# Hybrid mLSTM and HGRN2 layer on eight cores: conv sigmoid one group later, projection units reordered, recurrence inputs in two buffers, first tile begun with V

## The chip, the cores and the metric

The kernel runs on all eight cores of one Trainium2 chip. Each core works alone on its own streams: one prompt stream of 2048 frames and two running streams of 32 frames. The metric is device time in microseconds of the slowest core; lower is better.

## The reference, cut to what matters

One layer of width 2048 in bf16-tolerant arithmetic. A normalised input is projected to many columns; q and k of the first mixer go through a causal convolution of width four and a SiLU; two recurrences run over the stream; their outputs are gated and merged, and an MLP with hidden width 8192 follows.

```python
h = _rmsnorm(x, g_mix)
proj = h @ w_in
qk_pre, v_m, o_m, if_pre, f_h, i_h, q_h, g_h, gate_a, gate_b = jnp.split(proj, pts, axis=-1)
qk = jax.nn.silu(_causal_conv(qk_pad, w_conv, b_conv))        # conv of four taps over time
hm, C1, n1, m1 = _mlstm_chunkwise(q_m, k_m, vm, ig, lf_m, C0, n0, m0)
hm = _rmsnorm(hm, g_mnorm).reshape(B, T, D_M) * jax.nn.sigmoid(o_m)
oh, S1 = _hgrn2_chunkwise(qh, k_h, vh, lf_h, S0)
oh = _rmsnorm(oh.reshape(B, T, D_H), g_hnorm) * jax.nn.silu(g_h)
u = jax.nn.sigmoid(gate_a) * (hm @ w_branch_a) + jax.nn.sigmoid(gate_b) * (oh @ w_branch_b)
x = x + u @ w_out
x = x + jnp.square(jax.nn.relu(_rmsnorm(x, g_ffn) @ w_ff1)) @ w_ff2
```

## The kernel before, in words

**Tiles and units.** The prompt is cut into four tiles of 512 frames (tile 0 to 3); the 64 frames of the running streams form one more, small tile that goes along with tile 3 (the sample). All weights are cut into 64 units of 16 x 128 by 512 columns. A unit is two halves of 2 MB in HBM, cast to bf16 on the way into one of six half slots by DMAs that GpSimd issues (`ws_take`, line 328): a half is asked for as soon as its slot has been read. The list `order` fixes the sequence of all 256 units. For a 512-frame tile a unit is four groups of 16 matmuls, each group one PSUM bank; banks 0 to 3 take turns (`nbank`), so TensorE may be four groups ahead of whoever empties them. Banks 4 to 7 belong to the norms and recurrences.

**Phases of a tile.** `p12` (line 426) computes twelve units of projections in the order of `P12U` (line 318): K, K, Q, Q, V, V, QH, QH, IH, IH, FH, FH. Results go through three staging slots in buffer `aa` to DRAM scratch (`kS`, `qS`, `vS`, `qhS`, `iS`, `fS`), by DMAs that SP issues. After the second V come the two small gate products (`wif`, 32 matmuls) and their store `gS`. `p3` computes gates and merges the branches, `tm_units` the output projection, `ff` the MLP. While tile t is in `ff`, the recurrences of tile t+1 run beside it. Tile 0 differs: its recurrence runs beside its own last units, the norm of tile 1 and the first ten units of tile 1. After that come `p3`, the output projection, tile 1's last two units (FH) and `ff` of tile 0. For tiles 2 and 3 `p12` follows the output projection of the tile before, and the second norm of that tile (`norm2`, four blocks) runs beside its first groups.

**Work beside work.** Norms and recurrences are generators. `tick()` is called after each group of 16 matmuls and pulls the first generator `rate` steps further (1 a group, 1.5 in tile 1's ten units); a step is everything up to the next `yield`. The recurrence of a tile (`rec_p`, line 746) has 4 steps for the gates (`rm_gates`), 8 for each of four mLSTM blocks (`rm_block`), 11 for each of four HGRN2 blocks (`rh_block`): 80 in all. Instructions of one engine run in the order in which they were emitted, so a step's matmuls stand in TensorE's queue between two groups.

**Conv.** For a K or Q unit each group is copied from PSUM by ScalarE into a padded buffer, VectorE puts three frames of history before it and saves the last three, ScalarE multiplies by the last tap and adds the bias, VectorE adds the other three taps, ScalarE takes the sigmoid and VectorE multiplies into the staging slot. Two sets of buffers (pad, acc, sg, 6208 bytes apart) take turns; the first group of a unit uses the second set.

**Dependencies** are tracked in pages of 256 bytes (`PAGE`, `View.p`): an instruction waits for whatever last wrote or read a page that it touches, also where its own bytes are others.

**Recurrence inputs.** `rm_load` (line 570) and `rh_load` (line 659) issue three loads on SP for one block. There is one set of buffers: kin, qin, vin at 0 to 6144 in buffer `rr`, qh, iin, fin at 6144 to 14336. `rec_p` runs the gates, loads block 0, and then emits each block and after it the load of the next. The HGRN2 block writes its own output over its input fin and reads it again at its end.

**Start.** Tile 0's norm (`norm1`, line 409) has two x buffers: two blocks of 128 frames are loaded, and a buffer is loaded again once its block is through. Constants are copied and states zeroed on VectorE between the first and second block. The first unit is K, and its first group needs all four blocks. The weights for six halves are asked for at the outset.

## Time and profile before

| | us |
|---|---|
| three runs, median | 5147.76 |
| three runs, lowest and highest | 4794.28, 5405.52 |
| the profiled execution, its own time | 4794.18 |
| its span, slowest core (core 2) | 4792.8 |
| spans of the eight cores | 4759.9 to 4792.8 |
| TensorE busy on core 2 | 4115.4 (86%) |
| VectorE, ScalarE busy | 1396.7 (29%), 1294.5 (27%) |

All rows below are of core 2 in the profiled execution; positions are microseconds from the start of the span. PE is TensorE, DVE VectorE, ACT ScalarE, POOL GpSimd, SP the engine that issues the other DMAs. L292 is the helper for matmuls, L300 that for transposes, L261, L264, L267, L270, L274, L278 those for activation, copy on ScalarE, copy on VectorE, tensor_tensor, tensor_scalar and scalar_tensor_tensor; the names of the tiles tell which step it is (uh or rr and aa in the conv). A number in square brackets is the idle time of the engine before the instruction, with what ended it.

### The profile page before, as it was taken

To read this page: it belongs to the slowest core of one execution; us is meant where nothing else is said; L and a number is where in the kernel's file an instruction comes from. 1 tells how busy PE (TensorE), PEld (TensorE's weight loads), DVE (VectorE), ACT (ScalarE), POOL (GpSimd) and SP (SyncE) were. 2 spreads that over 40 slices of the span, in tenths; PEclk is the share of its full clock that TensorE was granted. 3 is DMA by queue.
4 is the path that set the end of the run, shared out by engine and by line. 5 is a ranking of instruction groups with operands and counts; after the bars stand their busy time and mean duration, and the time that the engine had idled before them with its cause. 6 is when DMAs were issued, how large, how long until landed. Compare 5 with 4: busy or idle time off the path is not lost.

```text
span 4792.8 us, 60034 instructions; the slowest of 8 cores (4759.9 to 4792.8 us)
## 1 busy us (share of the span) xinstructions
PE 4115.4 (86%) x22402; PEld 1970.0 (41%) x22402; DVE 1396.7 (29%) x2545; ACT 1294.5 (27%) x2496; POOL 275.1 (6%) x517
## 2 busy tenths in 40 slices
PE   4854379988999898798989898588998899989999
PEld 2322134434444343344444344244444445444444
DVE  4214442223441223503441213520353232211112
ACT  2324431123441111313441111422343321031112
POOL 0000000000000000000000000000000000000000
PEclk9976689999999999899999999789999999999999
DMA  7652259876777896697878897457677788656665
GB/s 139 126 121 73 57 114 180 163 152 128 146 147 146 184 166 144 127 178 124 147 137 152 175 170 153 83 121 148 141 144 154 150 179 157 124 114 127 127 127 116
DMA packets 132646, 666.13 MB, mean 139 GB/s; under 512 B 16032, under 2 KB 46120, under 8 KB 59336
## 3 DMA queue, kind: packets, MB, share of 16 engines
q0 software_dynamic: 73872, 536.94, 62.8%
q1 hardware_dynamic: 58488, 125.35, 7.8%
q8 instruction: 183, 3.00, 0.3%
q14 instruction: 103, 0.84, 0.1%
HBM read 1146.69 MB, written 52.45 MB: 250 GB/s over the span
## 4 chain that ended last, share of the span: by engine, by line
PE 68%; DMA 11%; DVE 9%; ACT 7%; issue 4%; DVEq 0%; ACTq 0%; SPq 0%; POOL 0%; POOLq 0%
PE psb L292 66%; DMA wslot<-wu 4%; ACT rr L261 4%; DVE rr L278 2%; DMA rr<-fS 2%; DMA rr<-qS 1%; DVE uh L278 1%; DVE rr L270 1%; PE psb L300 1%; ACT L261 1%; DMA xt<-xp 1%; ACT uh L261 1%; DMA rr<-gS 1%; DVE rr L274 1%; DMA fS<-aa 1%
## 5 line engine op out<-in xcount | busy, mean ns | idle before, releaser
L292 PE MATMUL psb<-uh,wslot 128*128 128x512 bf16 x4096 | 920.0, 384 | 8.2 <-ACT aa L261 4.9
L292 PE MATMUL psb<-wslot,aa 128*128 128x512 bf16 x4096 | 910.5, 382 | 15.4 <-ACT aa L261 14.9
L292 PE MATMUL psb<-ht,wslot 128*128 128x512 bf16 x3840 | 878.1, 391 | 50.3 <-DMA wslot<-wu 19.1
L292 PEld LDWEIGHTS psb<-wslot,aa 128*128 128x128 bf16 x4096 | 397.7, 98 | 494.1 <-issue 38.0
L292 PEld LDWEIGHTS psb<-uh,wslot 128*128 128x128 bf16 x4096 | 399.6, 99 | 485.0 <-issue 35.0
L292 PEld LDWEIGHTS psb<-ht,wslot 128*128 128x128 bf16 x3840 | 381.7, 100 | 524.3 <-issue 106.9
L270 DVE TENSOR_TENSOR xt<-psb,xt 128x512 f32<-128x512 f32 x320 | 221.2, 691 | 1077.9 <-PE psb L292 1077.9
L104 POOL DMA_DIRECT2D wslot<-wu x512 | 274.3, 540 | 4454.5 <-PE psb L292 4034.1
L261 ACT ACTIVATE rq<-psb 128x512 f32<-128x512 f32 (+1 forms) x320 | 166.7, 521 | 765.3 <-PE psb L292 754.9
L292 PE MATMUL psb<-xt,wslot 128*128 128x512 bf16 x1280 | 292.4, 391 | 13.7 <-ACT uh L264 11.9
L261 ACT ACTIVATE rr<-rr 128x512 f32<-128x512 f32 (+9 forms) x338 | 184.9, 550 | 397.0 <-DVE rr L270 114.2
L292 PE MATMUL psb<-rr 128*128 128x128 bf16 (+7 forms) x776 | 108.9, 238 | 196.3 <-DVE rr L270 108.6
L261 ACT ACTIVATE aa<-psb 128x512 f32<-128x512 f32 x160 | 95.5, 597 | 644.9 <-PE psb L292 618.3
L300 PE MATMUL psb<-ident_b,rr 128*128 128x128 bf16 (+3 forms) x912 | 82.4, 241 | 196.4 <-DVE rr L274 67.5
L292 PE MATMUL psb<-wslot,uh 128*128 128x512 bf16 x1024 | 230.9, 384 | 22.9 <-DVE uh L270 18.3
L270 DVE TENSOR_TENSOR rr<-psb,aa 128x512 f32<-128x512 f32 x128 | 88.6, 692 | 550.2 <-PE psb L292 550.0
L292 PE MATMUL psb<-hg,wslot 128*128 128x512 bf16 x1024 | 223.6, 379 | 0.0
L292 PEld LDWEIGHTS psb<-xt,wslot 128*128 128x128 bf16 x1280 | 127.1, 100 | 174.1 <-issue 34.8
L292 PE MATMUL psb<-wslot,ht 128*128 128x512 bf16 x768 | 175.9, 391 | 12.7 <-ACT rr L264 10.8
L261 ACT ACTIVATE rr<-xt 128x2048 bf16<-128x2048 f32 x36 | 68.6, 1907 | 386.2 <-DVE xt L270 243.4
L261 ACT ACTIVATE aa<-rq 128x512 bf16<-128x512 f32 x256 | 161.1, 629 | 33.8 <-DMA fS<-aa 8.1
L292 PEld LDWEIGHTS psb<-rr 128*128 128x128 bf16 (+4 forms) x776 | 68.7, 102 | 246.6 <-issue 225.6
(160 smaller groups left out, 2882.9 us busy)
## 6 DMA issues: line engine op xcount, KB each, us to landing
wslot<-wu POOLq DMA_DIRECT2D x512, 1024.0 KB, 12.7
xt<-xp SPq DMA_DIRECT2D x24, 1024.0 KB, 35.3
yp<-xt SPq DMA_DIRECT2D x16, 1024.0 KB, 19.9
fS<-aa SPq DMA_DIRECT2D x16, 512.0 KB, 11.5
rr<-fS SPq DMA_DIRECT2D x16, 512.0 KB, 5.5
rr<-xp SPq DMA_DIRECT2D x8, 1024.0 KB, 13.7
kS<-aa SPq DMA_DIRECT2D x8, 512.0 KB, 10.6
qS<-aa SPq DMA_DIRECT2D x8, 512.0 KB, 12.0
```

What stands on the lines that cost most here:

```text
L104: ins = self.eng[q].dma_start(out=out, in_=in_)
L261: return S.op("act", lambda: act_e.activation(out=out, in_=in_, func=func, **kw), reads, writes)
L270: return S.op("dve", lambda: dve_e.tensor_tensor(out=out, in0=in0, in1=in1, op=op), reads, writes)
L274: return S.op("dve", lambda: dve_e.tensor_scalar(out=out, in0=in0, scalar1=s1, scalar2=None, op0=op0), reads, writes)
L278: return S.op("dve", lambda: dve_e.scalar_tensor_tensor(out=out, in0=in0, scalar=scalar, in1=in1, op0=op0, op1=op1), reads, writes)
L292: ins = pe_e.matmul(out, lhsT=l, rhs=r, start=(i == 0), stop=(i == n - 1))
L300: ins = pe_e.transpose(out=out, in_=in_, identity=ident)
```

## The change

1. `P12U` becomes V, K, V, K, QH, Q, QH, Q, IH, IH, FH, FH. The gate products and the start of tile 0's recurrence follow the second Q, the eighth unit, in place of the second V, the sixth.
2. In the conv the sigmoid and the last product of a group are emitted after the three taps of the next group (`late`); those of a unit's last group at the unit's end.
3. The recurrence inputs get two sets of buffers, at 0 and 8192 in `rr`, that alternate by block. The load of block b+1 is emitted ahead of block b, the load of the first HGRN2 block ahead of the last mLSTM block where its data are ready, and the load of the first mLSTM block ahead of the gates. `rexp` moves to 6144.
4. The mLSTM block's normalisation is written without the reciprocal: two VectorE operations fewer net.
5. Tile 0 begins with V, frame block by frame block: the four x blocks have four buffers and are loaded at once, the norm of blocks 0 and 1 precedes V's first block, that of block b+1 precedes V's block b, and the constants and part of the memsets follow. The states are zeroed by a generator of 8 steps. The weights from the third half on wait until the fourth x block has landed.

```diff
-    P12U = [("K", 0), ("K", 1), ("Q", 0), ("Q", 1), ("V", 0), ("V", 1), ("QH", 0), ("QH", 1), ("IH", 0), ("IH", 1), ("FH", 0), ("FH", 1)]
+    P12U = [("V", 0), ("K", 0), ("V", 1), ("K", 1), ("QH", 0), ("Q", 0), ("QH", 1), ("Q", 1), ("IH", 0), ("IH", 1), ("FH", 0), ("FH", 1)]
...
+            if h == 2:
+                S._deps("pool", ws["gate"], ())
...
-    def p12(ctxs, lo, hi, cvbuf, cvoff):
+    def p12(ctxs, lo, hi, cvbuf, cvoff, pre=None):
...
+                    late = []
...
-                            ACT(sg[:], acc[:], AF.Sigmoid, acc.p(), sg.p())
-                            sp_ = lambda v: v[:].rearrange("p a b -> p (a b)").rearrange("p (a b) -> p a b", a=NB)
-                            STT(dst, sp_(acc), 1.0 if kind == "Q" else 1.0 / 16.0, sp_(sg), ALU.mult, ALU.mult, acc.p() + sg.p(), st.p())
+
+                            def fin(acc=acc, sg=sg, dst=dst):
+                                ACT(sg[:], acc[:], AF.Sigmoid, acc.p(), sg.p())
+                                sp_ = lambda v: v[:].rearrange("p a b -> p (a b)").rearrange("p (a b) -> p a b", a=NB)
+                                STT(dst, sp_(acc), 1.0 if kind == "Q" else 1.0 / 16.0, sp_(sg), ALU.mult, ALU.mult, acc.p() + sg.p(), st.p())
+                            if late:
+                                late.pop()()
+                            late.append(fin)
                         if p:
                             tick()
+                    if late:
+                        late.pop()()
...
+                        if pre is not None and (kind, u) == P12U[0]:
+                            pre(b)
...
-            if (kind, u) == ("V", 1):
+            if (kind, u) == ("Q", 1):
...
-    R_KIN, R_QIN, R_VIN, R_QH, R_IH, R_F = 0, 2048, 4096, 6144, 8192, 10240
+    R_KIN = 0
+    rm_in = lambda b, LB: (b_rr.v((b % 2) * 8192, BF16, 8, LB), b_rr.v((b % 2) * 8192 + 2048, BF16, 8, LB), b_rr.v((b % 2) * 8192 + 4096, BF16, 1024))
+    def rh_in(b, LB):
+        o = ((b + (LB == 32)) % 2) * 8192
+        return b_rr.v(o, BF16, 8, LB), b_rr.v(o + 2048, BF16, 1024), b_rr.v(o + 4096, F32, 8, LB)
+
...
-        rexp = b_rr.v(R_KIN, F32, 4, 4)
+        rexp = b_rr.v(6144, F32, 4, 4)
...
+        kin, qin, vin = rm_in(b, LB)
+        S.dma("sp", f"kin{b % 2}", kin[:].rearrange("p c l -> p (c l)"), T["kS"][b].rearrange("p c l -> p (c l)"), DR("K", tid, 0) + DR("K", tid, 1), kin.p())
+        S.dma("sp", f"qin{b % 2}", qin[:].rearrange("p c l -> p (c l)"), T["qS"][b].rearrange("p c l -> p (c l)"), DR("Q", tid, 0) + DR("Q", tid, 1), qin.p())
+        S.dma("sp", f"vin{b % 2}", vin[0:LB, :], T["vS"][b * LB:(b + 1) * LB, :], DR("V", tid, 0) + DR("V", tid, 1), vin.p())
...
-        S.op("dve", lambda: dve_e.reciprocal(out=sm[l, 1, :], in_=sm[l, 0, :]), r_sm, r_sm)
...
+        TT(sm[l, 1, :], sm[l, 0, :], sm[l, 0, :], ALU.mult, r_sm, r_sm)
         yield
-        TT(sm[l, 3, :], sm[l, 1, :], sm[l, 1, :], ALU.mult, r_sm, r_sm)
-        TT(sm[l, 3, :], sm[l, 3, :], den_sb[l, 0:4], ALU.mult, r_sm + den_sb.p(), r_sm)
-        ACT(sm[l, 3, :], sm[l, 3, :], AF.Ln, r_sm + eps_t.p(), r_sm, scale=1.0 / 256.0, bias=eps_t[l, :])
-        ACT(sm[l, 4, :], sm[l, 3, :], AF.Exp, r_sm, r_sm, scale=-0.5)
-        TT(sm[l, 5, :], sm[l, 4, :], sm[l, 1, :], ALU.mult, r_sm, r_sm)
+        STT(sm[l, 1, :], sm[l, 1, :], 256.0 * EPS, den_sb[l, 0:4], ALU.mult, ALU.add, r_sm + den_sb.p(), r_sm)
+        ACT(sm[l, 2, :], sm[l, 1, :], AF.Ln, r_sm, r_sm, scale=1.0 / 256.0)
+        ACT(sm[l, 5, :], sm[l, 2, :], AF.Exp, r_sm, r_sm, scale=-0.5)
...
+        qh, iin, fin = rh_in(b, LB)
+        S.dma("sp", f"qhin{b % 2}", qh[:].rearrange("p c l -> p (c l)"), T["qhS"][b].rearrange("p c l -> p (c l)"), DR("QH", tid, 0) + DR("QH", tid, 1), qh.p())
...
     def rec_p(T):
+        rm_load(T, 0)
         yield from rm_gates(T)
-        rm_load(T, 0)
         for b in range(T["NB"]):
-            yield from rm_block(T, b)
             if b + 1 < T["NB"]:
                 rm_load(T, b + 1)
+            elif T.get("rh_ok"):
+                rh_load(T, 0)
+            ok = T.get("rh_ok")
+            yield from rm_block(T, b)
         while not T.get("rh_ok"):
             yield
-        rh_load(T, 0)
+        if not ok:
+            rh_load(T, 0)
         for b in range(T["NB"]):
-            yield from rh_block(T, b)
             if b + 1 < T["NB"]:
                 rh_load(T, b + 1)
+            yield from rh_block(T, b)
...
-    S.dma("sp", "cst", cst[:], consts_d, (), cst.p())
+    x0v = [b_xt.v(0, F32, 2048), b_xt.v(8192, F32, 2048), b_rr.v(0, F32, 2048), b_rr.v(8192, F32, 2048)]
+    xn0v = [b_rr.v(16384, BF16, 2048), b_rr.v(20480, BF16, 2048)]
+    S.dma("sp", "xl0", x0v[0][:], xp[0:128, :], (), x0v[0].p())
+    S.dma("sp", "cst", cst[:, 0:128], consts_d[:, 0:128], (), cst.p())
     S.dma("sp", "par", par[:], params_d, (), par.p())
-    x0v = [b_xt.v(0, F32, 2048), b_xt.v(8192, F32, 2048)]
-    n10 = norm1(tiles[0], x0v, [b_rr.v(0, BF16, 2048), b_rr.v(4096, BF16, 2048)])
+    VCOPY(ident_b[:], cst[:, CO_ID:CO_ID + 128], cst.p(), ident_b.p())
+    ws["gate"] = x0v[3].p()
...
+    for b in range(1, 4):
+        S.dma("sp", f"xl{b}", x0v[b][:], xp[b * 128:(b + 1) * 128, :], (), x0v[b].p())
+    S.dma("sp", "cst", cst[:, 128:CW], consts_d[:, 128:CW], (), cst.p())
+
+    def pre0(b):
+        for bb in ([0, 1] if b == 0 else [b + 1] if b < 3 else []):
+            for _ in norm_block(x0v[bb][:], x0v[bb].p(), 128, xn0v[bb % 2], bb, PO_GMIX, tiles[0]["hT"], bb * 128):
+                pass
+        if b < 3:
+            return
+        S.dma("pool", "wif", wif[:].rearrange("p a b -> p (a b)"), wif_d, (), wif.p())
+        MEMSET(hist_p[:], 0.0, hist_p.p())
...
+        S.dma("sp", "cm", m_ins[0:4, 0:2], cm, (), m_ins.p())
+        bg["gens"].append(init_states())
+
+    def init_states():
+        for v in (Cbf, nbf, nm, m_in, Cm, Sbf, Sm, Pt0):
+            MEMSET(v[:], 0.0, v.p())
+            yield
...
-    p12([tiles[0]], 0, 12, b_uh, 0)
+    p12([tiles[0]], 0, 12, b_uh, 0, pre0)
```

## Rows read from the trace of the kernel before

**Rows 1.** Nine stretches: us, busy time (instructions) of each engine, TensorE clock, DMA share, GB/s

```profile
0.00:60.00 60.00, 7.68 (x65) 6.65 (x66) 23.32 (x40) 13.95 (x20) 4.04 (x11) 1.00 0.90 185
60.00:182.00 122.00, 100.90 (x419) 41.48 (x418) 51.95 (x96) 38.12 (x59) 6.35 (x12) 0.94 0.63 113
182.00:345.00 163.00, 115.80 (x605) 58.75 (x603) 30.70 (x75) 44.35 (x91) 6.15 (x12) 0.81 0.55 115
421.00:738.00 317.00, 186.32 (x887) 87.47 (x887) 132.37 (x242) 131.29 (x210) 10.00 (x19) 0.78 0.39 83
1061.00:1430.00 369.00, 334.59 (x1826) 166.53 (x1825) 149.58 (x303) 148.31 (x305) 21.91 (x42) 0.95 0.69 140
1440.00:1520.00 80.00, 80.00 (x373) 36.24 (x372) 9.00 (x13) 12.68 (x21) 6.32 (x12) 1.00 0.82 153
1913.00:2028.00 115.00, 83.37 (x381) 37.12 (x379) 62.44 (x106) 43.24 (x63) 6.94 (x12) 0.87 0.65 124
2028.00:2145.00 117.00, 111.90 (x515) 49.88 (x516) 0.37 (x1) 19.80 (x35) 7.38 (x14) 0.99 0.93 176
3007.00:3152.00 145.00, 76.13 (x541) 39.25 (x539) 79.67 (x177) 55.94 (x101) 4.22 (x8) 0.72 0.40 80
```

**Rows 2.** Timeline, start to first matmuls: start us, duration us, instruction

```profile
51.94 1.91 ACT L261 ACTIVATE rr<-xt 128x2048 bf16<-128x2048 f32 x1 [7.92 <-DMA xt<-xp]
...
59.78 6.58 PE L292 MATMUL psb<-xt,wslot 128*128 128x512 bf16 x18 [1.76 <-DVE xt L270]
```

**Rows 3.** TensorE's waits, 60 to 182 us: total us, times, longest

```profile
PE psb L292 <- ACT uh L264: 19.3, 9, 2.9
```

**Rows 4.** TensorE's waits, 182 to 345 us

```profile
PE psb L292 <- DMA rr<-qS: 32.0, 3, 15.9
PE psb L292 <- DVE rr L274: 10.2, 1, 10.2
```

**Rows 5.** TensorE's waits, 421 to 738 us

```profile
PE psb L292 <- DVE rr L270: 79.7, 7, 16.7
```

**Rows 6.** Timeline, conv of tile 0's first unit, one group and the copy two groups on

```profile
79.04 0.59 ACT L264 COPY uh<-psb 128x512 f32<-128x512 f32 x1 [0.94 <-DVE aa L278]
...
80.26 0.81 ACT L261 ACTIVATE uh<-uh,par 128x512 f32<-128x512 f32 x1 [0.64 <-DVE hist_p L267]
81.18 2.46 DVE L278 SCALAR_TENSOR_TENSOR uh<-uh,par 128x512 f32<-128x512 f32 x3 [1.01 <-ACT uh L261]
83.73 0.63 ACT L261 ACTIVATE uh<-uh 128x512 f32<-128x512 f32 x1 [2.65 <-DVE uh L278]
...
84.47 0.69 DVE L278 SCALAR_TENSOR_TENSOR aa<-uh 128x512 bf16<-128x512 f32 x1 [0.83 <-ACT uh L261]
...
90.71 0.59 ACT L264 COPY uh<-psb 128x512 f32<-128x512 f32 x1 [0.95 <-DVE aa L278]
```

**Rows 7.** DMA issues by line, whole span: count, KB each, median us to landing

```profile
rr<-fS SPq DMA_DIRECT2D x16, 512.0 KB, 5.5
...
qS<-aa SPq DMA_DIRECT2D x8, 512.0 KB, 12.0
...
rr<-kS SPq DMA_DIRECT2D x16, 256.0 KB, 6.6
```

**Rows 8.** Groups by line, ScalarE, 430 to 700 us: busy us, mean ns

```profile
L261 ACT ACT_TABLE_LOAD x24 | 30.8, 1283 | 46.2 <-DVE uh L278 32.2 <-DVE rr L270 9.1 <-DMA rr<-fS 4.7
```

**Rows 9.** Timeline, the gates beside the first groups of the feed-forward stage

```profile
1061.61 0.27 SPq L104 DMA_DIRECT2D rr<-gS  x1
...
1087.59 0.58 PE L292 MATMUL psb<-rr,ones_f 4*128 4x16 f32 x2 [13.55 <-DVE rr L274]
```

**Rows 10.** TensorE's waits, 1913 to 2028 us

```profile
PE psb L300 <- DVE rr L267: 24.2, 2, 13.9
```

**Rows 11.** TensorE's waits, 3007 to 3152 us

```profile
PE psb L300 <- DVE rr L267: 39.5, 3, 14.0
```

**Rows 12.** Timeline, matmuls of the sample for one unit

```profile
3030.01 3.62 PE L292 MATMUL psb<-hTs,wslot 128*128 128x64 bf16 x64
```

More of the change, by code:

```diff
@@ L580, in rm_block @@
         l = slice(0, LB)
-        kin, qin = b_rr.v(R_KIN, BF16, 8, LB), b_rr.v(R_QIN, BF16, 8, LB)
-        vin = b_rr.v(R_VIN, BF16, 1024)
+        kin, qin, vin = rm_in(b, LB)
         negM = b_rr.v(R_NEGM, F32, T["TT"])
@@ L670, in rh_block @@
         MID = LB // 2 - 1
[L671 removed]
+        qhin, iin, fin = rh_in(b, LB)
         f4 = lambda i: b_rr.v(R_T + i * 2048, F32, 4, LB)
@@ L913, in build_program @@
-    MEMSET(segm[:].rearrange("p (a b) -> p a b", a=4)[:, :, 0:1], 0.0, segm.p())
-    MEMSET(segs[:], 1.0, segs.p())
-    MEMSET(segs[:].rearrange("p (a b) -> p a b", a=4)[:, :, 0:1], 0.0, segs.p())
-    VCOPY(ident4[0:4, :], cst[0:4, CO_ID:CO_ID + 4], cst.p(), ident4.p())
-    VCOPY(bmask[0:4, :], cst[0:4, CO_BM:CO_BM + 4], cst.p(), bmask.p())
-    VCOPY(selm[0:4, :, :].rearrange("p a b -> p (a b)"), cst[0:4, CO_SEL:CO_SEL + 512], cst.p(), selm.p())
-    for i4 in range(4):
-        VCOPY(mask4[:, i4, :], cst[:, CO_M01:CO_M01 + 128], cst.p(), mask4.p())
@@ L929, in build_program @@
-    S.dma("sp", "cm", m_ins[0:4, 0:2], cm, (), m_ins.p())
-    for _ in n10:
-        pass
+    for b in range(1, 4):
[9 more added lines that the diff above has]
+        MEMSET(hist_p[:], 0.0, hist_p.p())
+        MEMSET(ones_f[:], 1.0, ones_f.p())
+        MEMSET(ones5[:], 1.0, ones5.p())
+        MEMSET(segm[:], 1.0, segm.p())
+        MEMSET(segm[:].rearrange("p (a b) -> p a b", a=4)[:, :, 0:1], 0.0, segm.p())
+        MEMSET(segs[:], 1.0, segs.p())
+        MEMSET(segs[:].rearrange("p (a b) -> p a b", a=4)[:, :, 0:1], 0.0, segs.p())
+        VCOPY(ident4[0:4, :], cst[0:4, CO_ID:CO_ID + 4], cst.p(), ident4.p())
+        VCOPY(bmask[0:4, :], cst[0:4, CO_BM:CO_BM + 4], cst.p(), bmask.p())
+        VCOPY(selm[0:4, :, :].rearrange("p a b -> p (a b)"), cst[0:4, CO_SEL:CO_SEL + 512], cst.p(), selm.p())
+        for i4 in range(4):
+            VCOPY(mask4[:, i4, :], cst[:, CO_M01:CO_M01 + 128], cst.p(), mask4.p())
+        VCOPY(mneg1[:], cst[:, CO_MNEG:CO_MNEG + 128], cst.p(), mneg1.p())
+        TT(oml_t[:], par[:, PO_LBL:PO_LBL + 8], par[:, PO_LBL + 8:PO_LBL + 16], ALU.subtract, par.p(), oml_t.p())
+        ACT(lb_t[:], oml_t[:], AF.Sigmoid, oml_t.p(), lb_t.p())
+        TS(oml_t[:], lb_t[:], -1.0, 1.0, ALU.mult, ALU.add, lb_t.p(), oml_t.p())
+        TS(noml_t[:], oml_t[:], -1.0, None, ALU.mult, None, oml_t.p(), noml_t.p())
+        S.dma("sp", "cconv", hist_s[:].rearrange("p a b c -> p (a b c)"), cconv, (), hist_s.p())
+        S.dma("sp", "cm", m_ins[0:4, 0:2], cm, (), m_ins.p())
+        bg["gens"].append(init_states())
```

26 lines of the change are left out of this document (2 added, 24 removed).

## The prediction

> **What bounds the kernel now.** I read the table by stretches first, because the share of TensorE over the whole span hides which stages lose the time. In a dense feed-forward stretch 373 matmuls take 80 us, 214.5 ns each, at a granted clock of 1.00 (the 2.4 GHz level); a unit of 64 matmuls is therefore 13.7 us [rows 1]. That is the measure for all other stretches, and in it the kernel is bound by TensorE. Second I read, for the stretches that fall short of it, what TensorE waited for. Four kinds of stretch fall short. (a) The start: the first matmul on weights begins at 59.78 us, 7.8 us after the last block's square, which had itself waited for its x rows [rows 2]. (b) The conv units: 60 to 182 us holds six units and the two gate products (32 matmuls, 6.9 us), 89.3 us of work in 122 us; the wait that is named most is for ScalarE's copy out of PSUM [rows 1, 3]. (c) Tile 0's recurrence, 182 to 345 us: six units (82.4 us) in 163 us, with 32 us of waiting for q blocks and 10.2 us for the gates [rows 1, 4]. (d) Tile 1's ten units, 421 to 738 us: 137 us of units in 317 us, at a clock of 0.78, and TensorE waits mostly for VectorE's results in the recurrence [rows 1, 5]. Tiles 2 and 3 repeat (b) beside the second norm: 115 and 145 us [rows 1]. The three feed-forward stages with a recurrence (one shown) lose about a tenth [rows 1].
>
> **The conv chain, and why order matters.** One group, from the timeline: copy 0.59, history copies, scaled copy 0.81, three products 2.46, sigmoid 0.63, product 0.69. Two groups begin 11.67 us apart (79.04 to 90.71), 5.84 us each, while TensorE makes a group in 3.43 us [rows 6]. The copy of the next group stands behind the sigmoid on ScalarE, and the sigmoid waits 2.65 us for VectorE. TensorE may be four PSUM banks ahead, then it waits. After the change the sigmoid of group j stands behind the scaled copy of group j+1, so it runs under the next three products. Not every time: buffers are tracked in pages of 256 bytes, and the end of the first buffer's sigmoid output and the start of the second buffer's padded input are in one page. So in the third group of a unit the late sigmoid waits for that group's three products after all, and the last group has no successor. Placing the instructions by hand with the durations of rows 6 gives some 20.5 us for four groups (5.1 each) in place of 23.4. By itself that is little. The larger part is the alternation: a conv unit and a unit without conv need 27.5 us of TensorE and 20.5 + 4 x 0.6 = 23 us of the chain, so the second unit absorbs what the first has left over, and the four banks suffice.
>
> **The terms.** Gains are positive, in us; in brackets both ends.
>
> Start: +24 (11 to 31). The four x loads go out together, and the weights from the third half on wait for the last. By the 185 GB/s of the first 60 us [rows 1] the first two blocks of 1 MB land between 13 us (alone) and 25 us (beside all else). The norm chain of 7.8 us puts the first matmul at 21 to 33 us. V's four blocks run at some 6 us each, as 18 matmuls now take 6.58 us at the start [rows 2], and blocks 2 and 3 put some 4 us of transposes and copies between them, since the norm writes pages that the matmuls read. V ends at 45 to 65 us; I take 52. Now the first unit ends at 59.78 + 6.58 + 46 x 0.2145 = 76.2. Constants and memsets go behind V under conv units and cost nothing as long as VectorE has 4 us in a unit; without that cover some 12 us.
>
> Tile 0's conv units: +33 (19 to 33). 122 less 89.3 is 32.7; the low end is the wait alone [rows 3].
>
> Tile 0's recurrence: +37 (15 to 60). It starts two units later, so 16 of its steps, not 24, lie in this tile. TensorE's busy time beyond the units is 115.8 - 82.4 = 33.4 us [rows 1], two thirds of it 22. With two input buffers a block's loads go out before the block before it, some eight groups (27 us) ahead, and the 32 us of waits for q go [rows 4]. What is late next is the gates. SP now issues k, q and v ahead of the gates' read, and q waits for the last Q unit's store: conv tail, some 10 us, and 12.0 us to land [rows 7]. I put the gates' wait at 22 us (10.2 as now, to 40). 82.4 + 22 + 22 = 126 in place of 163. On SP, behind the waiting q load, stands the store of the first IH unit; it has three staging slots, so nobody waits for it at once.
>
> Tile 1's ten units: +40 (0 to 90). Here both chains share ScalarE and VectorE, and TensorE, in order, waits for the recurrence's operands behind conv work: 79.7 us in seven places, up to 16.7 [rows 5]. The recurrence now has 52 steps here in place of 44; they lie over V, K, V, K and so on at 1.5 a group, so about half of them fall beside units without conv. The late sigmoid hides 2.1 us (sigmoid 0.63, table load 1.28 and the hand-over) [rows 6, 8] in about ten of sixteen groups, 21 us. The loads of the HGRN2 blocks, now issued only when the block before is read out, give an estimated 5 us in each of four blocks, a little under one landing of the f load, 5.5 us [rows 7], 20 us. That the recurrence simply moves its waits to other groups is the low end.
>
> Feed-forward stages with a recurrence, three of them: 0 in sum (-45 to +25). The waits for f that the double buffer removes are paid for at the gates: the gates' read is issued at 1061.61 us and TensorE waits 13.55 us until 1087.59 [rows 9], and three loads of 256 KB now go out ahead of it, each 6.6 us to landing [rows 7]. By the rows the wait grows by between 0 and three such landings beside each other, say 5 us a tile, and as much comes back later. The Trainium skill (DMA: Bandwidth & Descriptors, "Queues, rings and completion order") says that one engine's queue is consumed in ring order and that a semaphore's increment lands after earlier writes of the same DMA engine; by it the gates can't overtake the three loads, and the sum would be 15 us worse, 4588. No row here shows two such reads behind each other.
>
> Tile 2's conv units: +37 (20 to 55). 115 us now for four units (54.9) and the transposes of four norm blocks (some 5), 55 us lost. After: the norm blocks fall beside V, K, V; one conv unit still has them, and TensorE waits there as now (24.2 us for two) [rows 10]. I leave 18.
>
> Tile 3's: +50 (30 to 77). 145 us for three and a half units (48), the sample's groups (14) and norm (5), so 77 lost, and 39.5 of it are waits for the norm's operands [rows 11]. The sample's matmuls take 3.62 us in each of four units [rows 12]. The sample adds four short conv groups a unit, some 2 us each, so chain and units nearly meet: I leave 27, most of it the norm's waits.
>
> The short sums in the mLSTM block lose two small VectorE operations net, a reciprocal among them; they lie under matmuls, 0. Everything from 4206 us on is untouched, as are the phases between.
>
> Sum: 24 + 33 + 37 + 40 + 0 + 37 + 50 = 221. The profiled execution took 4794.18 us, so 4573. That execution agrees with the lowest of the three runs shown; the median is 5147.76, 7% above, with a spread of 611. The forecast is for an execution like the profiled one.
>
> **Rivals.** *The following unit doesn't absorb the conv tail* (its copies out of PSUM stand behind the tail on ScalarE, and TensorE waits there). Then a group costs 5.1 in place of 5.84 in 64 groups, 47, plus the start and tile 0's recurrence: 108, giving 4686. For it: ScalarE is in order, and rows 3 name that copy. Against: 23 us of chain in 27.5.
>
> *The recurrence in tile 1 hides wholly and the gates stay as they are*: 50 and 25 more, 4498. For it: VectorE is busy 132 and ScalarE 131 of 317 us [rows 1]. Against: each waits for the other.
>
> *Slower: the clock.* The change turns few long waits into many short ones; if TensorE's granted clock then stays at 1.2 GHz through the units of the first phase, each costs 13.7 us more. Sixteen of the 46 such units eat the whole gain; twenty-one make 4861. For it: 0.78 and 0.72 in tiles 1 and 3 [rows 1]. Against: 0.94 in tile 0's conv units, where the waits are of 3 us at most [rows 1, 3]. The Trainium skill (TensorE: Matmul & The Clock Gate, "HAM oscillation — how this bites in real kernels") describes such a kernel, whose waits put it back to the slow clock in each round; the trace bears it out only where waits are long.
>
> *The weights become the bound*: with eight units without a wait and their stores, the DMA engines are busy 0.93 and TensorE 111.9 of 117 us [rows 1]. So they just suffice; a microsecond a unit would give 4619. This is within the forecast's own range, as is the case that the sigmoid isn't late at all because of the shared page (21 back, 4594).
>
> **How the numbers follow.** Forecast 0.73, own range 4490 to 4660; conv tail not absorbed 0.12; all hidden in tile 1 0.10; the clock 0.05. The ends of all terms together would be 4423 and 4744, which won't come together; the range reaches to the two nearer rivals, 4450 to 4710. About 2% (96 us, a time of 4698) is what a measurement tells from no change. Faster by more: the forecast, the all-hidden case and half of the first rival, 0.86; within 2%: 0.09; slower: 0.05.
>
> **What would show it.** First matmul on weights before 35 us and V done near 52; tile 0's units up to Q1 with no wait for the copy out of PSUM; no wait of TensorE for q in tile 0; a gates' wait of 15 to 30 us there and 15 to 20 in the feed-forward stages; 275 us in place of 317 for tile 1's ten units; 78 and 95 us for the stretches of 115 and 145. Wrong would be: waits for copies in V and QH units, a clock under 0.9 in tile 0, or tile 1 still over 300 us.

## The result, and the profile after

| us | before | after |
|---|---|---|
| the profiled execution | 4794.18 | 4598.44 |
| its span, slowest core | 4792.8 (core 2) | 4596.9 (core 1) |
| TensorE busy on that core | 4115.4 (86%) | 4078.4 (89%) |
| its mean granted clock | 0.936 | 0.947 |
| ratio after to before | | 0.9588 [0.9524, 0.9652] |

The change takes 4.1% off, 196 us between the two profiled executions; the forecast was 221. Some executions run longer on one die at a lower granted clock (the 5147.76 shown before, two of the four of after at 4693 us, all three of g2 below); they, and the cores of such a die, are left out of every comparison here.

First the stretches that answer to those in [rows 1], table by stretches of after, core 1 (us, busy time and instructions of PE, PEld, DVE, ACT, POOL, the granted clock, DMA share, GB/s). In order: the start, tile 0's units and gate products, its last four units, tile 1's ten units, the first feed-forward stage, tile 2's units, tile 3's.

```profile
0.00:60.00 60.00, 17.86 (x97) 10.38 (x98) 15.01 (x17) 12.25 (x19) 4.04 (x11) 0.91 0.91 185
60.00:172.00 112.00, 112.00 (x512) 49.80 (x511) 56.24 (x114) 38.77 (x61) 8.51 (x16) 0.99 0.93 167
172.00:269.00 97.00, 72.61 (x404) 37.28 (x402) 23.39 (x50) 34.82 (x66) 3.53 (x7) 0.86 0.66 134
350.00:639.00 289.00, 193.11 (x957) 92.93 (x956) 140.18 (x267) 140.17 (x232) 9.48 (x18) 0.82 0.50 91
964.00:1333.00 369.00, 328.56 (x1830) 164.82 (x1828) 148.53 (x295) 148.31 (x306) 22.13 (x42) 0.95 0.76 142
1816.00:2003.00 187.00, 178.60 (x851) 81.28 (x850) 62.55 (x106) 58.69 (x91) 14.01 (x25) 0.98 0.93 171
2849.00:3125.00 276.00, 225.89 (x1473) 109.52 (x1472) 87.16 (x205) 82.17 (x167) 14.75 (x26) 0.88 0.64 128
```

From 60 to 172 us TensorE shows no gap (112.00 of 112.00), where it was busy 100.90 of 122 [rows 1]; tile 2 is now at 0.98 of the full clock. Tiles 1 and 3 are not: 0.82 and 0.88. What TensorE waits for there is in the waits, after, core 1 (total, times, longest): tile 0's last units, tile 1, then two rows of tile 3.

```profile
PE psb L292 <- DVE rr L274: 21.3, 1, 21.3
...
PE psb L292 <- DVE rr L270: 48.7, 8, 14.3
PE psb L300 <- DVE rr L270: 22.6, 6, 7.1
...
PE psb L292 <- ACT rr L264: 33.9, 7, 5.2
PE psb L300 <- DVE rr L267: 7.1, 1, 7.1
```

Gone on this core are the 19.3 us for the copy out of PSUM [rows 3] and the 32.0 us for q [rows 4]; the gates' wait in tile 0 went from 10.2 to 21.3. Tile 1 waits for the recurrence as before, 48.7 us in place of 79.7 [rows 5]. In tile 3 the 39.5 us for the norm [rows 11] are 7.1. What is left there is ScalarE's copy, the conv chain itself, and it is not new: before, core 2, the waits of the whole of tile 3 (3000 to 3298 us) have

```profile
PE psb L292 <- ACT rr L264: 29.8, 7, 6.6
```

Core 1 shows the start of tile 0 at its best. On the other seven cores the gates' wait there is 10 to 14 us (9 to 13 before), and on six of the eight cores TensorE does wait for copies before the gate products, 2 to 14 us in all (21 to 24 before). On core 2 it is the plain copy of a unit without conv into a staging slot whose last store, of K, has not landed; after, core 2, a row of the waits from 60 to 190 us and ScalarE's timeline:

```profile
PE psb L292 <- ACT aa L264: 13.6, 1, 13.6
```

```profile
165.41 2.77 ACT L264 CAST aa<-psb 128x512 bf16<-128x512 f32 x4 [12.59 <-DMA kS<-aa]
```

The slowest core is not the same one in two runs, and single waits differ from core to core. So the time went where this table says (ff 0, 1 and 2 are the feed-forward stages of tiles 0, 1 and 2): length of each stage in us, each the median over the eight cores of the profiled execution, from the first matmul on weights of a stage to that of the next (tile 0 from the start of the span to the end of its last unit).

| kernel | tile 0 | tile 1, ten units | ff 0 | tile 2 | ff 1 | tile 3 | ff 2 | time |
|---|---|---|---|---|---|---|---|---|
| before | 339 | 315 | 534 | 217 | 546 | 298 | 583 | 4794 |
| after | 268 | 289 | 521 | 186 | 534 | 276 | 556 | 4598 |
| e1 sigmoid at once | 273 | 315 | 524 | 191 | 535 | 286 | 558 | 4651 |
| e2 conv units in a row | 294 | 289 | 525 | 204 | 526 | 278 | 564 | 4652 |
| e3 one input set | 290 | 311 | 533 | 186 | 552 | 276 | 579 | 4694 |
| e4 old start | 276 | 288 | 523 | 186 | 535 | 275 | 566 | 4609 |
| h1 before + late sigmoid | 339 | 296 | 536 | 207 | 542 | 278 | 585 | 4753 |
| h2 before + two sets | 307 | 304 | 532 | 227 | 521 | 298 | 561 | 4728 |
| i1 before + new order | 297 | 329 | 534 | 191 | 553 | 284 | 585 | 4743 |
| i2 after, 1.5 steps in tile 0 | 287 | 268 | 523 | 187 | 535 | 275 | 563 | 4605 |
| f1 after, pages apart | 273 | 279 | 522 | 186 | 535 | 254 | 565 | 4581 |
| g1 after, sets apart | 273 | 282 | 522 | 186 | 531 | 267 | 565 | 4595 |
| f2 after, gates' read first | 266 | 288 | 516 | 186 | 535 | 275 | 555 | 4596 |
| f3 after, norm ahead | 256 | 288 | 520 | 186 | 537 | 273 | 556 | 4594 |
| f4 = f1 + f2 + f3 | 265 | 278 | 516 | 186 | 534 | 258 | 557 | 4565 |
| i3 = f4 + 1.5 steps in tile 0 | 279 | 258 | 516 | 185 | 535 | 257 | 563 | 4558 |

The stages that are left out (tile 1's norm, 77 to 80 us, the merges and output projections) differ by 7 us at most. Within one run the cores differ by up to 17 us in ff 0 (after: 516 to 533), by their waits for the gates. Two executions of one kernel differ by some 10 us (after: 4598.44 and 4606.77), and a stage that an edit leaves alone can do the same (ff 2 reads 556 to 566 in runs that change nothing there; tile 0 reads 274 in g2, whose edit is not in the conv). Most edits have one such time, so differences of that size are not shown to come from the edit.

### The profile page after: what moved, and what is told of

Its sections match the earlier page's. It is cut to its first block, busy times and chain, and to the rows that moved or that the text cites. A ratio compares the mean times of both kernels' runs of the same rounds, so it can differ in the third digit from the quotient of the medians.

```text
span 4596.9 us, 59879 instructions; the slowest of 8 cores (4559.4 to 4596.9 us)
## 1 busy us (share of the span) xinstructions
PE 4078.4 (89%) x22402; PEld 1959.7 (43%) x22402; DVE 1388.3 (30%) x2509; ACT 1285.0 (28%) x2492; POOL 276.2 (6%) x517
## 4 chain that ended last, share of the span: by engine, by line
PE 75%; DMA 9%; DVE 6%; ACT 6%; issue 3%; SPq 0%; DVEq 0%; ACTq 0%; POOL 0%; POOLq 0%
PE psb L292 74%; DMA wslot<-wu 4%; ACT rr L261 3%; PE psb L300 1%; DMA rr<-gS 1%; DMA rr<-qS 1%; DMA xt<-xp 1%; ACT L261 1%; DVE rr L270 1%; DVE rr L278 1%; DVE rr L274 1%; DVE uh L278 1%; DMA fS<-aa 1%; DMA rr<-xp 1%; ACT uh L261 0%
## 5 line engine op out<-in xcount | busy, mean ns | idle before, releaser
L292 PE MATMUL psb<-wslot,aa 128*128 128x512 bf16 x4096 | 901.8, 380 | 15.1 <-ACT aa L261 14.9
L292 PE MATMUL psb<-ht,wslot 128*128 128x512 bf16 x3840 | 868.7, 388 | 42.3 <-DMA wslot<-wu 16.4
L261 ACT ACTIVATE rr<-rr 128x512 f32<-128x512 f32 (+8 forms) x340 | 188.1, 556 | 383.3 <-DVE rr L270 119.7
L292 PE MATMUL psb<-xt,wslot 128*128 128x512 bf16 x1280 | 279.5, 380 | 0.0
L292 PE MATMUL psb<-rr 128*128 128x128 bf16 (+7 forms) x776 | 108.2, 236 | 100.6 <-DVE rr L270 48.7
L292 PEld LDWEIGHTS psb<-wslot,uh 128*128 128x128 bf16 x1024 | 98.9, 98 | 143.9 <-issue 32.3
## 6 DMA issues: line engine op xcount, KB each, us to landing
wslot<-wu POOLq DMA_DIRECT2D x512, 1024.0 KB, 13.7
yp<-xt SPq DMA_DIRECT2D x16, 1024.0 KB, 19.3
```

The lines of the kernel that those rows point to most:

```text
L261: return S.op("act", lambda: act_e.activation(out=out, in_=in_, func=func, **kw), reads, writes)
L292: ins = pe_e.matmul(out, lhsT=l, rhs=r, start=(i == 0), stop=(i == n - 1))
```

## Experiments: one part taken out of the change

**e1.** The sigmoid and product at once, all else as after.

```diff
-                            if late:
-                                late.pop()()
-                            late.append(fin)
+                            fin()
```

> The changed kernel with the conv's sigmoid and last product emitted at once again, all else as changed (4598 us profiled). Theory: the alternation of units absorbs the conv tail, the late sigmoid matters only where ScalarE and VectorE are shared with a recurrence or with the sample: tile 0's units up to Q1 stay without waits (within 3 us), tile 1's ten units lose 10 to 20 us (289 to about 304), tile 3's twelve units lose 5 to 15; 15 to 40 us in all, some 4625. Rival: the late sigmoid does most of the conv's gain; then tile 0's conv units lose over 15 us too and the whole 60 or more.

4651.48 us, 53 more: between the theory's 40 and the rival's 60. Tile 1 goes back to 315, more than the 304 of the theory, tile 3 loses 10, tile 2 and tile 0 some 5 each.

**e2.** The order without the alternation, gates after the second V.

```diff
-    P12U = [("V", 0), ("K", 0), ("V", 1), ("K", 1), ("QH", 0), ("Q", 0), ("QH", 1), ("Q", 1), ...
+    P12U = [("V", 0), ("K", 0), ("K", 1), ("Q", 0), ("Q", 1), ("V", 1), ("QH", 0), ("QH", 1), ...
-            if (kind, u) == ("Q", 1):
+            if (kind, u) == ("V", 1):
```

> The changed kernel with the units in the order V, K, K, Q, Q, V, QH, QH, IH, IH, FH, FH, the gates after the sixth unit again; sigmoid still late. Theory: the alternation is what hides the conv: tile 0 up to the gates loses 15 to 30 us against its units' work, tile 2's twelve units 15 to 30 (187 to about 210), tile 3's 10 to 30, tile 1's 10 or more; 60 to 100 in all, 4660 to 4700. Rival (the late sigmoid does most): under 30 us in all.

4652.44 us, 54 more, short of the theory's 60. It lies in tile 0 (26) and tile 2 (18); tile 3 loses 2, where the theory had 10 to 30. In tile 0 the gate products are done at 172 us (median), 5 us sooner than after the change (177), but with six units behind them in place of eight (13.7 us each): 22 us lost to the conv. The wait for its copy is back; e2, core 5, waits from 60 to 173 us:

```profile
PE psb L292 <- ACT uh L264: 17.1, 9, 3.2
```

Tile 1 is as long as after, though eight steps of the recurrence fewer lie in it; i2 below has as few steps there, with the alternation.

**e3.** One set of recurrence inputs at 0 to 14336 in `rr`, with the old `rec_p`.

> The changed kernel with one set of recurrence inputs and the loads after the blocks, gates ahead of the first load, as before the change. Theory: the 42 us that the three feed-forward stages gained come from the second set: their HGRN2 halves lose some 20 us each (61.9 us for four units back to 68 to 74), the first stage gets 15 us back at the gates, tile 0 loses some 30 us of waits for q; tile 1's ten units lose 10 to 20; 70 to 100 in all, 4670 to 4700. Rival: the gain in the feed-forward stages is a matter of the clock or of DMA load elsewhere; then these stages stay within 10 us of the changed kernel's (533, 525, 566).

4694.13 us, 96 more, as the theory has it: the largest part of the change. The three feed-forward stages lose 12, 18 and 23 us, tile 0 22, tile 1 22. In tile 0 the wait for q is back, and the gates' wait is 10.7; e3, core 2, waits from 176 to 291 us:

```profile
PE psb L292 <- DMA rr<-qS: 15.6, 1, 15.6
```

**e4.** The start of before.

> The changed kernel with the start of before (two x buffers, all four blocks normed ahead of the first unit, weights asked for at the outset), V still the first unit. Theory: the new start was worth 8 us: K0 then begins some 8 us later than now (68.4 to about 76) and nothing else moves; 4606. Rival: the held-back weights cost the changed kernel something later in the first units, so the old start gives some of it back and the whole is within 4 us of 4598 or below.

4609.37 us, 11 more, near the 8 that were expected; tile 0 takes 8 more. The difference in the whole is hardly larger than that between two executions of after; the 8 of tile 0 are the better reading.

## Experiments: one part alone on the kernel before

After e1 and e3, both of which put tile 1 back to its old length, the theory was that late sigmoid and input sets pay there only together. **h1** is before with `late` alone, **h2** before with two input sets and the new `rec_p` alone.

> The kernel before with the late sigmoid alone. Theory: in tile 1 the late sigmoid and the two input sets pay only together (with either taken out of the changed kernel its ten units are at 311 to 315 us, where before has 315 and after 289): here tile 1 stays at 308 to 316, the conv units of tiles 0, 2 and 3 give 15 to 35, the whole is 4765 to 4790 where before takes 4803 to 4808. Rival: the parts add up: tile 1 falls to 290 to 300, the whole to 4735 to 4760.

> The kernel before with the two sets of recurrence inputs and their earlier loads alone. Theory: tile 1's ten units stay at 308 to 316 us, as for the late sigmoid alone; the three feed-forward stages take 520, 535 and 556 us where before has 534, 546 and 583, and tile 0's recurrence gains 10 to 30; the whole is 4715 to 4745. Rival: the parts add up: tile 1 falls to 290 to 295, the whole to 4690 to 4715.

The theory fell. h1: 4753.28, tile 1 at 296; the late sigmoid alone gives 19 there, and 20 in tile 3. h2: 4727.65, tile 1 at 304, 11 less. If both gain by themselves over before and yet after without either is no better than before, something else in the change must cost tile 1 its gain. **i1**, before with the new order alone:

> The kernel before with the new order of units, and with it the gates and tile 0's recurrence after the second Q, alone. Theory: the order by itself costs tile 1 (eight more steps of the recurrence lie in it): its ten units take 320 to 335 us where before has 315; tile 0's units before its recurrence gain 20 to 30, tile 2's stretch 15 to 20, and the whole is 4755 to 4785. Rival: the order is neutral or a gain in tile 1 (300 to 316), and it is the parts that hinder each other; the whole is 4735 to 4760.

4743.19: 42 us less in tile 0, 26 in tile 2, 14 in tile 3, and 14 more in tile 1, as the theory said for that stage (the whole is lower than it said). The waits of tile 1, i1, core 1:

```profile
PE psb L292 <- DVE rr L270: 88.4, 8, 21.5
```

It is the wait of [rows 5], grown from 79.7 us in seven places to 88.4 in eight. **i2** takes the eight steps of the recurrence that the later start leaves over for tile 1 out of it again:

```diff
-    tiles[0]["rm_ready"] = lambda: start_rec(tiles[0])
+    tiles[0]["rm_ready"] = lambda: (start_rec(tiles[0]), bg.update(rate=1.5))
```

> The changed kernel with 1.5 steps of the recurrence a group in tile 0 in place of 1, so that 24 steps lie there, as in the kernel before, and tile 1 has eight fewer. Theory: the eight steps are what the order costs in tile 1: its ten units take 272 to 280 us where they take 289, tile 0's units 5 to 12 more; the whole 0 to 10 us less. Rival: tile 1 is bound by how often the two chains meet, not by the number of steps: 285 to 290, and the whole 5 to 12 us more.

Tile 1 takes 268 us, 21 less, and tile 0 287, 19 more, where the theory had 5 to 12; the whole is 4604.59, 6 more. So beside four units of tile 0 the eight steps cost as much as in tile 1, about 20 us, and bringing them back wins nothing. They are what the order costs tile 1: i1 shows the cost, i2 that it goes with them. With as many steps in tile 1, i2 has 268 there and e2 289: the alternation is worth 21 us in tile 1 too, and in e2 the two just cancelled.

The single parts over before (whose medians beside them are 4804 to 4806): late sigmoid 51, two sets 76, order 63, and 11 for the start from e4, 201 in all, beside 196 between the profiled executions and some 206 from these medians. Over the whole kernel the parts nearly add up, though in no single stage; the normalisation, which comes next, is not among them.

**g2.** The old normalisation of the mLSTM block in the changed kernel.

> The changed kernel with the mLSTM block's normalisation as it was, reciprocal and all; nothing else differs. Theory: it lies under matmuls, and the whole is within 8 us of the changed kernel on the median core. Rival: it stands in the chain that tile 1 and the feed-forward stages wait for: tile 1's ten units 4 to 10 us longer, the whole 10 to 25 us longer.

On cores 0 to 3 tile 1 takes 288 to 289 us, as after; the rival's 4 to 10 us more are not there. The theory is not borne out either. TensorE's waits in a feed-forward stage for the state update `nm`, which stands behind these sums on VectorE, are longer; ff 0 of after, core 1, and of g2, core 0:

```profile
PE psb L292 <- DVE nm L278: 4.8, 4, 1.4
```

```profile
PE psb L292 <- DVE nm L278: 6.9, 4, 1.7
```

Over the three stages they are 5, 5 and 7 us in after, 7, 7 and 11 in g2 (medians; before 7, 7 and 10). The spans of the compared cores have medians of 4604 to 4608 in its three executions, where after has 4577, some 30 less; no stage shows more of that than such stages vary by, so beyond the 8 us of waits it stays open.

## Experiments: what is still lost after the change

**f1, g1.** In tile 3 the conv shows the shared pages at work. Timeline of after, core 1, second K unit; `rr` is the conv's buffer there, the number in brackets the wait and what ended it.

```profile
2942.09 0.59 ACT L264 COPY rr<-psb 128x512 f32<-128x512 f32 x1 [1.42 <-DVE aa L278]
...
2946.84 0.63 ACT L261 ACTIVATE rr<-rr 128x512 f32<-128x512 f32 x1 [2.71 <-DVE rr L278]
...
2948.47 0.59 ACT L264 COPY rr<-psb 128x512 f32<-128x512 f32 x1 [1.00 <-DVE aa L278]
```

The sigmoid at 2946.84 should run under the next group's taps and waits for them, 2.71 us: the page between the two sets, as the prediction had it. The copies at 2942.09 and 2948.47, into the padded input of a set, wait for the late product of a group that reads the same set's accumulator: pad and acc of a set share a page too, and with the product now late that holds up ScalarE's next copy. g1 puts the sets 6400 bytes apart, f1 also the three buffers of a set.

```diff
-                            o = cvoff + cv["i"] * 6208
+                            o = cvoff + cv["i"] * 6400
...
-... cvbuf.v(o + 2064, F32, ns, sl), cvbuf.v(o + 4128, F32, ns, sl)
+... cvbuf.v(o + 2304, F32, ns, sl), cvbuf.v(o + 4352, F32, ns, sl)
```

> The two buffer sets of the conv, and within a set the padded input and the accumulator, lie on separate pages of the dependency tracking; nothing else differs. Theory: half of what the conv units of the rest tiles still lose is waits for such a shared page (after the change VectorE's evictions and product wait 1 to 1.4 us for each other several times a group, and the sigmoid 2.7 us for the taps of the group after the next); tile 1's ten units take 270 to 280 us instead of 289, tile 3's 265 to 272 instead of 276, the whole 10 to 35 us less (about 4575). Rival: VectorE itself is what the units wait for (it is busy most of a conv unit), and the page waits only fill what it would wait anyway: within 10 us of the changed kernel.

> Of the pages that the conv's buffers share, only the one between the two sets is taken away (sets 6400 bytes apart); padded input, accumulator and sigmoid output of one set still share theirs. Theory A: the page between the sets, which the prediction reckoned with, is the lesser part; tile 1's ten units take 284 to 288 us (289 after the change, 278.5 with all pages apart) and tile 3's stretch 264 to 274 (276 and 254). Theory B: it is the whole of it: tile 1 at 280 or less and tile 3 at 258 or less.

f1: 4580.73; tile 1 at 279, tile 3 at 254, even less than forecast for this edit. g1 lies between: 282 and 267. So both pages count: 7 and 8 us in tiles 1 and 3 for the one between the sets, 3 and 13 more for those within a set. Tile 0 takes 5 us more in both, no more than in g2. TensorE's wait for the copy in tile 3, f1, core 2, is down from 33.9, and what is left stands ahead of V, the two QH units and the gate products, the units that follow a conv unit:

```profile
PE psb L292 <- ACT rr L264: 20.0, 4, 5.5
```

**f2.** The gates' read ahead of the first block's loads.

```diff
-        rm_load(T, 0)
-        yield from rm_gates(T)
+        gates = rm_gates(T)
+        next(gates)
+        rm_load(T, 0)
+        yield
+        yield from gates
```

> The gates' small read is issued ahead of the first block's three loads; nothing else differs. Theory: the wait of 27 to 32 us for the gates at the start of the first feed-forward stage, which about half of the cores show after the change and none before it (13 to 15 us on each), is the read standing behind the three loads: all eight cores show 13 to 15 us again, and the whole is 5 to 15 us shorter. The second feed-forward stage keeps its 6 to 34 us, as in the kernel before. Rival: the read is late because of the stores and the weight traffic around it, not the three loads: some cores still wait 27 us or more there, and the whole stays within 5 us.

Timeline of after, core 1: three loads of 256 KB, the read, and its first use 30.5 us later; then, in the waits, f2's slowest core.

```profile
965.24 0.45 SPq L104 DMA_DIRECT2D rr<-kS  x1
965.74 0.44 SPq L104 DMA_DIRECT2D rr<-qS  x1
966.27 1.36 SPq L104 DMA_DIRECT2D rr<-vS  x1
967.90 0.38 SPq L104 DMA_DIRECT2D rr<-gS  x1
...
998.44 0.41 DVE L274 TENSOR_SCALAR rr<-rr 4x512 f32<-4x512 f32 x1 [40.01 <-DMA rr<-gS]
```

```profile
PE psb L292 <- DVE rr L274: 15.8, 1, 15.8
```

Where the read goes first (before, e3, f2, f4) the wait in this stage is 12.8 to 16.0 us on 31 of 32 cores, 22.7 on one. Where it stands behind the three loads (after, e1, e2, e4) it is 26.9 to 31.8 on 14 of 32 cores and 14.9 to 22.3 on the others. The other runs agree: at most 18.1 where the read is first (h1, i1, i3), 23 or more on 20 of 40 cores where it is not (h2, i2, g1, f1, f3). The mechanism is as the theory says; 5 us come off the stage's median, and 3 off the whole (4595.83), less than the theory asked and less than two executions differ by. In the second feed-forward stage the wait runs from 6 to 33 us among the cores of before, and from 6 to 34 in f2: there it is not the three loads.

**f3.** Square and scale of the next block ahead of the V pass of this one; the first pass after its own block.

```diff
-        for bb in ([0, 1] if b == 0 else [b + 1] if b < 3 else []):
-            for _ in norm_block(...): pass
+        if b == 0:
+            next(n0[0])
+        for _ in n0[b]:
+            pass
+        if b < 3:
+            next(n0[b + 1])
```

> In the first tile the norm's square and scale of the next row block are issued ahead of the V pass of the block before, and the first V pass starts once its own block is normed; nothing else differs. Theory: the 8 us between two V passes are ScalarE's square behind the copy of the pass just computed, and the first pass at 32.8 us waits for the second block's norm: the first V unit ends near 55 us instead of 68, the whole 10 to 13 us less. Rival: the V passes wait for the input blocks and the weights, which land as late as 31 us: the unit ends at 63 us or later, and less than 6 us is gained.

Timelines of V's passes, after (core 1) and then f3 (core 5):

```profile
32.77 5.14 PE L292 MATMUL psb<-wslot,xt 128*128 128x512 bf16 x16 [1.75 <-DVE xt L270]
...
38.01 0.58 ACT L264 CAST aa<-psb 128x512 bf16<-128x512 f32 x1 [10.39 <-PE psb L292]
38.49 1.91 ACT L261 ACTIVATE rr<-rr 128x2048 bf16<-128x2048 f32 x1
...
46.33 5.19 PE L292 MATMUL psb<-wslot,xt 128*128 128x512 bf16 x16 [1.75 <-DVE xt L270]
```

```profile
26.86 6.04 PE L292 MATMUL psb<-wslot,xt 128*128 128x512 bf16 x16 [10.61 <-DMA wslot<-wu]
...
35.96 3.61 PE L292 MATMUL psb<-wslot,xt 128*128 128x512 bf16 x16 [2.16 <-DVE xt L270]
...
42.63 3.61 PE L292 MATMUL psb<-wslot,xt 128*128 128x512 bf16 x16 [2.16 <-DVE xt L270]
```

After, the passes begin 13.56 us apart: the square at 38.49 stands on ScalarE behind the copy of the pass just made. In f3 the later ones begin 6.67 us apart, and V ends at 52 us, not 70 (medians). But the time falls by 5 only, to 4593.75. Tile 0 as a whole gains 12 of the 18 at the start, and the median span of the cores 7. TensorE's waits for copies in tile 0 grow with each step: 0 to 14 us over the cores of after, 7 to 12 in f3, 17 to 23 in f4. They are seen best in f4, core 2: table by stretches (the DMA share counts a packet whole where it starts, so it can pass 1), then ScalarE and TensorE in the timeline.

```profile
90.00:120.00 30.00, 29.84 (x137) 13.62 (x139) 13.43 (x26) 10.55 (x17) 2.12 (x4) 1.00 1.02 172
120.00:150.00 30.00, 16.44 (x67) 6.75 (x66) 7.59 (x14) 3.76 (x6) 2.12 (x4) 0.83 1.03 169
```

```profile
157.32 2.77 ACT L264 CAST aa<-psb 128x512 bf16<-128x512 f32 x4 [15.70 <-DMA kS<-aa]
...
158.43 16.36 PE L292 MATMUL psb<-xt,wslot 128*128 128x512 bf16 x62 [17.88 <-ACT aa L264]
```

The DMA engines are busy all the time; a store of K issued at 100.96 us gives its staging slot back 56 us later, the copy waits for the slot and TensorE for the copy. This second store of K takes 13 to 16 us over the cores of before, 21 to 43 in after, 34 to 44 in f3 and 51 to 56 in f4. Sooner started and denser, tile 0 runs into its transfers.

**f4, i3.** The three edits together, and the same with 1.5 steps in tile 0.

> The three edits of the runs above together, as a version that may beat both kernels. Theory: their gains add up but for some cover, 25 to 60 us less than the changed kernel (4540 to 4575 beside its 4600), about 0.95 of the kernel before. Rival: the gains lie where later waits take them back, and it is within 15 us of the changed kernel (ratio 0.957 to 0.960).

> The three edits of f4_all_three (pages apart, the gates' read first, the norm ahead) with 1.5 steps a group in tile 0. Theory: 0 to 10 us less than f4_all_three's 4565. Rival: tile 0, where the transfers are the bound, pays for the steps as much as tile 1 gains: 4560 to 4580.

f4: 4565.16 and 4565.93, 33 less than after. i3: 4553.85 to 4558.74, 0.948 [0.946, 0.9501] of before, the fastest here. Its gain over f4, 7 us, lies in tile 1 (20 less) against 14 more in tile 0.

## Why the prediction was right or wrong

The forecast was made on the profiled execution: 221 us less were forecast, 196 were measured, 4573 against 4598. The terms that failed are of both signs and partly cancel, so that the total came out near is in part luck. On the medians the terms that were put at 24, 33, 37, 40, 0, 37 and 50 read 5, 25, 41, 26, 52, 31 and 22, 202 in all. By steps, on the medians of the table where nothing else is said:

**Start, +24: too large.** The first unit ends 5 us sooner (75 and 70), 8 on the profiled cores; e4 gives 8 in tile 0. The first pass began at 32.77, the late end of the 21 to 33. The step that failed is that blocks 2 and 3 "put some 4 us of transposes and copies between them": 8.4 us lie between two passes (13.56 less 5.14), the square among them. f3 has V done at 52, as forecast, and there the tile takes a third back by its transfers, which the term had not priced.

**Tile 0's conv units, +33: right in kind, 25 in size**, 29 on the profiled cores. On core 1 TensorE has no gap and no wait for the copy is left [rows 3]; the alternation does it, as e2, with conv units in a row, loses 22 up to the gates. On the other cores the stores take part of it: the prediction said that the transfers "just suffice", and on six of eight cores they do not quite.

**Tile 0's recurrence, +37: measured 39** on the two profiled cores: 163 us for six units before, 97 for four after, and two more at 27; 41 on the medians. The gates' wait of 22 came as 21.3 on core 1 alone, by luck of that core; the others have 10 to 14. And a third of TensorE's 33.4 us of recurrence was counted here as a gain and charged nowhere.

**Tile 1, +40: measured 26.** This is where it belonged. The step that failed is "about half of them fall beside units without conv", by which eight more steps had no price; i2 gives it, 21 us. The late sigmoid was set at 21 (h1: 19), the loads at 20 (h2: 11), and another 10 are lost to shared pages (f1).

**Feed-forward stages, 0: measured 52** (13, 12 and 27); 42 between the two profiled cores. The step that failed is that the removed waits "are paid for at the gates". That holds on part of the cores, in the first stage, and no further. e3 and h2 show that the input sets are the main source: TensorE's waits for VectorE in the HGRN2 blocks, 11, 12 and 14 us in the three stages of before and 12, 13 and 14 in e3 (medians), are gone in after and in h2. Some 7 us of shorter waits for `nm` come from the normalisation (g2), which the prediction put at 0 because it lies "under matmuls". In ff 0 of before, core 2, the waits in question are

```profile
PE psb L292 <- DVE nm L278: 6.9, 4, 1.7
PE psb L292 <- DVE rr L270: 6.4, 2, 5.5
...
PE psb L300 <- DVE rr L270: 3.4, 3, 1.7
```

And the removed waits were priced too low, since a wait there costs more than its length. On cores 3, 5 and 7 of after, whose gates' wait is near that of before (15.4 to 15.7 us), TensorE waits 26 us in ff 0 in place of 36 to 37, and the stage is 17 us shorter. Timeline of before, core 2, in the HGRN2 blocks, and a stretch of it:

```profile
1329.75 9.23 PE L292 MATMUL psb<-wslot,aa 128*128 128x512 bf16 x42
...
1392.48 1.48 PE L292 MATMUL psb<-rr 128*64 128x64 bf16 x8 [5.49 <-DVE rr L270]
...
1395.50 5.63 PE L292 MATMUL psb<-uh,wslot 128*128 128x512 bf16 x16
```

```profile
1380.00:1400.00 20.00, 13.35 (x57) 5.96 (x56) 7.07 (x12) 8.07 (x16) 1.05 (x2) 0.74 0.81 159
```

After a wait of 5.49 us the next 16 full matmuls take 5.63 us; 16 of the row above take 3.5 (9.23 for 42). The granted clock of the stretch is 0.74. So 5.5 us of waiting cost 7.6. After the change no such wait is left in these blocks, and the granted clock from 1068 to 1328 us (core 1) reads 1.00. A longer wait at the gates, where the stage begins with one anyhow, costs its length only: 31.8 us on core 1 against 15.5 on core 7, 532.7 us against 516.4.

The rule of the Trainium skill (DMA: Bandwidth & Descriptors, "Queues, rings and completion order") that was weighed against this term does not say that the gates "can't overtake" the loads: the section adds that completion is not in order of issue over the DMA engines of a queue. f2 agrees with both: behind the loads the read is late on 14 of 32 cores, ahead of them on one. In size it was 5 us in the first stage and nothing to be seen in the other two, not 15.

**Tile 2, +37: measured 31.** i1 has 26 of it, h1 9.

**Tile 3, +50: measured 22.** 27 us were to be left; 55 are, and TensorE's waits for the copy alone make 33.9. The step that failed is "chain and units nearly meet", with what is left "most of it the norm's waits". The norm's waits did go, to 7.1; the waits for the copy, 24.8 of the 77 us lost before and not named in the prediction, stayed. They stand inside the sample's groups (14 us) and ahead of the units that follow a conv unit (20); after, core 1, TensorE:

```profile
2901.51 9.52 PE L292 MATMUL psb<-wslot,ht 128*128 128x512 bf16 x32 [5.21 <-ACT rr L264]
...
2949.20 1.01 PE L292 MATMUL psb<-hTs,wslot 128*128 128x64 bf16 x16 [4.68 <-ACT rr L264]
2955.11 16.93 PE L292 MATMUL psb<-ht,wslot 128*128 128x512 bf16 x64 [4.89 <-ACT rr L264]
```

The chain is longer by the page waits: the prediction counted the page between the sets and did not see those within a set, and without both (f1) the gain is 44. Then the waits inside the sample's groups are gone and the 20 us ahead of the next units remain.

**The rivals.** In tiles 0 and 2 the following unit absorbs the conv tail: TensorE's waits for the conv's own copies before the gates are at most 5 us on any core, where before had 19 to 22, and none are left in tile 2. In tile 3, with the sample's groups in the chain, it does not: there the first rival holds, and its sign, waits for copies in V and QH units, came. Tile 1 does not hide wholly. The clock went the other way, 0.936 to 0.947. The transfers bind in part after the change (not on core 1, with a DMA share of 0.93 and no gap, but by 13.6 us on core 2), and on every core once tile 0 starts earlier (f3, f4), through the stores. Of the signs, the first matmul and the missing wait for q came; the gates' wait of 15 to 30 us in tile 0 came on one core of eight; V done near 52 and "275 us" for tile 1's ten units did not. A granted clock under 0.9 in tile 0, a sign of being wrong, is there from 172 to 269 us (0.86), but it was 0.81 there before [rows 1]. The chances for a faster kernel, added as the prediction says, make 0.89 and not 0.86.

## What to carry to other kernels

When work is moved out of one stage, charge it to the stage where it lands: here eight steps cost 20 us in either. When a use is made later, list what shares a page with its buffers, within a set as well as between sets, since a late reader holds up the next writer. And price a wait of TensorE in dense work with the matmuls after it, which run slower: here 11 us of such waits were worth 17. When a table of waits is read for what a change will remove, add up the lines that it will not: 24.8 us in tile 3 were in the same table as the norm's 39.5.

## What the runs showed that was not expected

- A wait of 5.5 us was followed by 16 matmuls at 5.63 us in place of 3.5, at a granted clock of 0.74 around it.
- A small read behind three loads of 256 KB on the same queue let TensorE wait 27 to 32 us on 14 of 32 cores and 15 to 22 on the others, in the same four runs. What tells the cores apart was not found.
- At a DMA share of 1.03 a 512 KB store took 56 us to give its buffer back; the same store took 13 to 16 us in before, where tile 0 was less dense (DMA share 0.63 [rows 1]), and the median of all such stores of K in after, core 1, is 9.4 us.
